# Two adaptive tiles per weight tile in columns 14 to 21, and shift products split between the first two raw tiles

### What does this kernel compute?

```python
c_act = jax.nn.silu(c)
for l in range(DEPTH):                       # DEPTH = 2
    mod = c_act @ w_ada[l] + b_ada[l]        # 1024 x 9216: the "adaptive" weights
    sh1, sc1, g1, sh2, sc2, g2, sh3, sc3, g3 = jnp.split(mod, N_MOD, axis=-1)
    x = x + 0.5 * g1[:, None, :] * swiglu(modulate(x, sh1, sc1), ffn1_gate[l], ffn1_up[l], ffn1_down[l])
    x = x + g2[:, None, :] * token_mix(modulate(x, sh2, sc2), ...)
    x = x + 0.5 * g3[:, None, :] * swiglu(modulate(x, sh3, sc3), ffn2_gate[l], ffn2_up[l], ffn2_down[l])

def modulate(x, shift, scale):
    return rms_norm(x) * (1 + scale[:, None, :]) + shift[:, None, :]
def swiglu(u, w_gate, w_up, w_down):         # 1024 -> 2816 -> 1024
    return (jax.nn.silu(u @ w_gate) * (u @ w_up)) @ w_down
```

### What was edited?

`beside(j)` is 2 for columns 14 to 21 and 1 otherwise: behind each gate and up tile of these columns two adaptive tiles stand instead of one, in the list and on all engines. `first_two` takes each raw tile when its turn comes, computes the first tile's shift products ahead of it, and puts the factor line and the second tile's shift products between the two raw tiles (the factor line stood one eighth of a tile earlier). The shift sums move from the third to the fifth eighth of the second tile, ScalarE's copy of the shift products goes behind the copy of the factor line, and VectorE reads the shift sums one step later.

```diff
--- before.py
+++ after.py
@@ -12,16 +12,22 @@
     return [(a, min(step, n - a)) for a in range(0, n, step)]
 
 
+def beside(j):
+
+    return 2 if 14 <= j < 22 else 1
+
+
 def plan():
 
 
     t, side = [], []
 
-    def fm(name, nk, c):
+    def fm(name, nk, c, beside=1):
         for k0, n in chunks(nk, 8):
             t.append((name, k0, n, c * 128, 128, True))
-            if side:
-                t.append(side.pop(0))
+            for _ in range(beside):
+                if side:
+                    t.append(side.pop(0))
 
     def pair(n0, c0, n1, c1):
         t.append((n0, 0, 8, c0 * 128, 128, True))
@@ -40,9 +46,9 @@
                     if j == 0:
                         pair(g, 0, g, 1)
                 else:
-                    fm(g, 8, j)
+                    fm(g, 8, j, beside(j))
                     if u:
-                        fm(u, 8, j)
+                        fm(u, 8, j, beside(j))
             for m in range(8):
                 for k0, nk in chunks(n, 8):
                     t.append((d, a + k0, nk, m * 128, 128, True))
@@ -488,7 +494,7 @@
             TE.matmul(o, w_hi(i, k), h, start=False, stop=False)
             return TE.matmul(o, w_hi(i, k), l, start=False, stop=last)
 
-        def fm(g, name, nk, c, h, l, key, k0=0, r0=0):
+        def fm(g, name, nk, c, h, l, key, k0=0, r0=0, ada=1):
             o = take(g)
             for a, n in chunks(nk, 8):
                 i = get(name, k0 + a, c * 128)
@@ -497,7 +503,8 @@
                     pe.wait_ge(*s_dve[(*key, r0 + k)])
                     ins = three(o[:, :], i, j, h[:, k, :], l[:, k, :], k == 0, k == nk - 1)
                 ins.then_inc(*s_pe.up(("w", i), ("ps", g)))
-                side()
+                for _ in range(ada):
+                    side()
 
         def tm(g, name, nk, w, per, h, l, key, beside=None):
             os = [take((g, b)) for b in range(4)]
@@ -565,13 +572,14 @@
                 ins = TE.matmul(o[:, 0:128], col("sel", 0, 128)[q4(b), :], r[q4(b), :], start=True, stop=True)
             ins.then_inc(*s_pe.up(("ps", ("r", st))))
 
-        def shift_products(st, o, both):
+        def shift_products(st, i, j):
             pe.wait_ge(*s_dve["shifts", st])
-            for j, i in enumerate(both):
-                for k in range(8):
-                    TE.matmul(o[0:32, sl(j)], shifts[:, k, :], w_lo(i, k), start=k == 0, stop=False)
-                    ins = TE.matmul(o[0:32, sl(j)], shifts[:, k, :], w_hi(i, k), start=False, stop=k == 7)
-            ins.then_inc(*s_pe.up(("ps", ("shift", st))))
+            o = bank(("shift", st))
+            for k in range(8):
+                TE.matmul(o[0:32, sl(j)], shifts[:, k, :], w_lo(i, k), start=k == 0, stop=False)
+                ins = TE.matmul(o[0:32, sl(j)], shifts[:, k, :], w_hi(i, k), start=False, stop=k == 7)
+            if j == 1:
+                ins.then_inc(*s_pe.up(("ps", ("shift", st))))
 
         def shift_sums(st):
             pe.wait_ge(*s_act["shift copied", st])
@@ -582,17 +590,21 @@
         def first_two(st, last, two_tiles, r):
             half = 4 - bank_of[last] // 4 * 4
             row_banks[st] = 4 - half
-            both = [get(n, 0, c * 128) for _, n, c in two_tiles]
             if st in MOD:
-                shift_products(st, take(("shift", st), half), both)
-            for j, ((g, _, _), i) in enumerate(zip(two_tiles, both)):
+                take(("shift", st), half)
+            for j, (g, n, c) in enumerate(two_tiles):
+                i = get(n, 0, c * 128)
+                if st in MOD and j == 0:
+                    shift_products(st, i, 0)
                 o = take(g, half + 2 + j)
                 for k in range(8):
                     if (j, k) == (0, 4):
                         square_sums(st, take(("ms", st), half + 1))
-                    if (j, k) == (0, 7):
+                    if (j, k) == (1, 0):
                         quarter_row(st, r)
-                    if (j, k) == (1, 2) and st in MOD:
+                        if st in MOD:
+                            shift_products(st, i, 1)
+                    if (j, k) == (1, 4) and st in MOD:
                         shift_sums(st)
                     pe.wait_ge(*s_dve["raw", st, k])
                     ins = three(o, i, k, uh[:, k, :], ul[:, k, :], k == 0, k == 7)
@@ -642,9 +654,9 @@
                         side_by_side(((("g", st, 1), g, 1), (("u", st, 1), u, 1)), ("u", st))
                     elif u or jj > 1:
                         key = ("u" if u else "raw", st)
-                        fm(("g", st, jj), g, 8, jj, uh, ul, key)
+                        fm(("g", st, jj), g, 8, jj, uh, ul, key, ada=beside(jj))
                         if u:
-                            fm(("u", st, jj), u, 8, jj, uh, ul, key)
+                            fm(("u", st, jj), u, 8, jj, uh, ul, key, ada=beside(jj))
                 for m in range(8):
                     fm(("d", st, a0, m), d, n, m, fh, fl, ("h", st), a0, a0)
             while tiles.side:
@@ -1090,10 +1102,11 @@
                     SC.activation(crow[:], crow[:], ACT.Silu).then_inc(*s_act.up(("crow", st)))
                 get(n, 8 * g + k, 0)
 
-        def fm(name, nk, c, k0=0, st=None):
+        def fm(name, nk, c, k0=0, st=None, ada=1):
             for a, n in chunks(nk, 8):
                 get(name, k0 + a, c * 128)
-                side(st)
+                for _ in range(ada):
+                    side(st)
 
         def tm(name, nk, per):
             for k0, n in chunks(nk, per):
@@ -1130,9 +1143,6 @@
 
         def first_two(st, names, row_copy):
             (n0, c0), (n1, c1) = names
-            if st in MOD:
-                act.wait_ge(*s_pe["ps", ("shift", st)])
-                SC.activation(tmp[3][0:32, 256:512], bank(("shift", st))[0:32, 0:256], ACT.Copy).then_inc(*s_act.up(("shift copied", st)))
             get(n0, 0, c0 * 128)
             if st == "s":
                 act.wait_ge(*s_dve["fin mean"])
@@ -1144,6 +1154,9 @@
                     *s_act.up(("root", st), frees=("ms", st)))
             act.wait_ge(*s_pe["ps", ("r", st)])
             SC.activation(fours(row_copy), row_of(st), ACT.Copy).then_inc(*s_act.up(("row", st), *row_freed(st)))
+            if st in MOD:
+                act.wait_ge(*s_pe["ps", ("shift", st)])
+                SC.activation(tmp[3][0:32, 256:512], bank(("shift", st))[0:32, 0:256], ACT.Copy).then_inc(*s_act.up(("shift copied", st)))
             get(n1, 0, c1 * 128)
 
         def normed(st):
@@ -1170,7 +1183,7 @@
                     if jj == 1 and u and not first:
                         get(g, 0, 128)
                     elif jj > (0 if u else 1) and not (first and jj < 4):
-                        fm(g, 8, jj, 0, st)
+                        fm(g, 8, jj, 0, st, beside(jj))
                     if not u:
                         act.wait_ge(*s_dve["relu", st, jj])
                         SC.activation(s[:], s[:], ACT.Square).then_inc(*s_act.up(("square", st, jj)))
@@ -1190,7 +1203,7 @@
                     if jj == 1 and not first:
                         get(u, 0, 128)
                     elif jj and not (first and jj < 4):
-                        fm(u, 8, jj, 0, st)
+                        fm(u, 8, jj, 0, st, beside(jj))
                     act.wait_ge(*s_dve["prod", st, jj])
                     if a0:
                         act.wait_ge(*s_pe["ps", ("d", st, a0 - CHUNK_FF, 7)])
@@ -1740,7 +1754,7 @@
                         V.tensor_tensor(ul[:, k - 1, :], tmp[(k - 1) % 4][:], uh[:, k - 1, :].bitcast(F32), SUB).then_inc(*s_dve.up(("u", st, k - 1)))
                 if k == 1:
                     get(n1, 0, c1 * 128)
-                if k == 1 and st in MOD:
+                if k == 2 and st in MOD:
                     dve.wait_ge(*s_pe["ps", ("shift sums", st)])
                     V.tensor_scalar(small[:, 80:82], bank(("shift", st))[:, 256:258], (-0.125 if st[0] == "m" else 1.0) / 16, None, MUL).then_inc(
                         *s_dve.up(("shift sums", st), frees=("shift", st)))
```

### What does the profiler show before the change?

How to read it: one execution, slowest core, us unless ns; L and a number is a source line. 1 busy time by engine, 2 the same in 40 slices (tenths; PEclk the granted TensorE clock), 3 DMA queues, 4 the chain that set the end, 5 groups by cost and what they waited for, 6 DMA issues and landing times. The chain is left out here.

```text
span 3362.0 us, 40911 instructions
## 1 busy us (share of the span) xinstructions
PE 3315.1 (99%) x16752; PEld 2689.0 (80%) x16752; DVE 1800.1 (54%) x3022; ACT 1230.4 (37%) x2073; POOL 245.2 (7%) x218
## 2 busy tenths in 40 slices
PE   8999999999999999999999999999999999999999
PEld 7888887778888788888877888887778777878887
DVE  7666646666565743344666653335463555464433
ACT  3222336644222332223465432224332444233322
POOL 0000210002000200011200010003112000020000
PEclk9999999999999999999999999999999999999999
DMA  7565322123565632323311322323222223132232
GB/s 252 204 214 195 129 79 79 42 79 106 192 227 193 207 95 89 106 82 122 101 39 36 103 91 86 107 84 104 88 72 67 71 85 118 54 110 88 95 108 80
DMA packets 120362, 376.37 MB, mean 112 GB/s; under 512 B 13296, under 2 KB 28272, under 8 KB 120176
## 3 DMA queue, kind: packets, MB, share of 16 engines
q1 hardware_dynamic: 120176, 373.76, 33.8%
HBM read 371.61 MB, written 2.10 MB: 111 GB/s over the span
## 5 line engine op out<-in xcount | busy, mean ns | idle before, releaser
L1656 DVE TENSOR_TENSOR s_wl<-s_raw,s_wh 128x1024 fp32r<-128x1024 f32 (+3 forms) x645 | 709.9, 1101 | 800.7 <-ACT s_wh L1082 800.0
L487 PE MATMUL ps<-s_uh,s_wl 128*128 128x512 f32 x2632 | 1049.2, 399 | 4.9 <-DVE s_wl L1656 3.7
L489 PE MATMUL ps<-s_ul,s_wh 128*128 128x512 f32 x2632 | 1026.6, 390 | 0.0
L488 PE MATMUL ps<-s_uh,s_wh 128*128 128x512 f32 x2632 | 1025.6, 390 | 0.0
L1082 ACT ACTIVATE s_wh<-s_raw 128x1024 fp32r<-128x1024 f32 (+3 forms) x645 | 587.8, 912 | 529.0 <-PE ps L489 365.6
L487 PEld LDWEIGHTS ps<-s_uh,s_wl 128*128 128x128 f32 x2632 | 494.6, 188 | 115.1 <-issue 11.6
L489 PEld LDWEIGHTS ps<-s_ul,s_wh 128*128 128x128 f32 x2632 | 494.4, 188 | 104.9
L488 PEld LDWEIGHTS ps<-s_uh,s_wh 128*128 128x128 f32 x2632 | 495.0, 188 | 99.6 <-issue 2.2
L487 PE MATMUL ps<-s_fh,s_wl 128*128 128x512 f32 x960 | 374.1, 390 | 2.7 <-DVE s_wl L1656 2.7
L489 PE MATMUL ps<-s_fl,s_wh 128*128 128x512 f32 x960 | 373.5, 389 | 0.0
L488 PE MATMUL ps<-s_fh,s_wh 128*128 128x512 f32 x960 | 373.5, 389 | 0.0
(11 more groups left out here) (468 smaller groups left out, 3664.8 us busy)
## 6 DMA issues: line engine op xcount, KB each, us to landing
s_raw<-w SPq DMA_DIRECT2D x616, 512.0 KB, 3.6
s_raw<-w SPq DMA_DIRECT2D x96, 192.0 KB, 2.4
s_raw<-w SPq DMA_DIRECT2D x64, 256.0 KB, 2.6
s_raw<-w SPq DMA_DIRECT2D x19, 128.0 KB, 2.0
s_x<-x SPq DMA_DIRECT2D x4, 512.0 KB, 6.3
out<-s_x SPq DMA_DIRECT2D x8, 256.0 KB, 2.2
s_raw<-w SPq DMA_DIRECT2D x4, 420.0 KB, 4.0
s_crow<-crow SPq DMA_DIRECT2D x2, 512.0 KB, 6.8
```

The lines of the kernel that those rows point to most:

```text
L487: TE.matmul(o, w_lo(i, k), h, start=first, stop=False)
L488: TE.matmul(o, w_hi(i, k), h, start=False, stop=False)
L489: return TE.matmul(o, w_hi(i, k), l, start=False, stop=last)
L1656: V.tensor_tensor(wl[w][:, 0:n], raw[t % NRAW][:, 0:n], wh[w][:, 0:n].bitcast(F32), SUB).then_inc(*s_lo.up(("lo", t)))
```

### How fast was the old version?

| | us |
|---|---|
| median of 3 runs | 3357.75 (3354.54 to 3359.41) |
| the profiled execution | 3363.72 (span 3362.0) |
| PE busy | 3315.1 (99%) |
| DVE busy | 1800.1 (54%) |
| ACT busy | 1230.4 (37%) |
| a full split on DVE (L1656), mean, all widths | 1.101 |
| an adaptive product on DVE (L1665), mean | 1.256 |
| an FFN's product and low part on DVE (L1810, L1686), mean | 0.687, 0.692 |
| PE's waits for the low part ahead of a matmul (L487), whole span | 9.8 in 15 waits |
| PE's waits for the low part ahead of the shift products (L572) | 4.7 in 3 waits |
| PE's waits ahead of the factor line (L565) | 1.5 in 2 waits |

### What was predicted before the run?

TensorE was taken to bound the kernel. From 3357.75 us, less 7.5 (last down phase) and 2 (factor line, shift products), plus 1 (new waits) and 0.5 (shift copy), came about 3350 us, range 3344 to 3356.

### What happened to the run time?

Slower: a run takes 0.88% more time than it did.

The changed kernel takes 3386.49 us (median of 4 runs, 3384.71 to 3388.02), the kernel before in the same comparison 3357.38 us (3354.54 to 3359.41). The ratio is 1.0088, with a 95% interval of 1.0076 to 1.01: 29.1 us slower. The profiled execution of the changed kernel has a span of 3385.8 us.

A forecast was written before the change was run, and what follows sets the result against it.

The forecast's parts named there:

- 7.5 us gained in the last down phase of the second FFN: End of the second FFN: adaptive tiles still mixed in cost 35 matmuls, 7.8 us; moving them earlier returns 7.5 us.
- 2 us by the moved factor line and shift products: Over seven boundaries: TensorE begins after the first raw tile's split alone, factor line gets 0.7 us more; about 2 us returned.
- 0.5 us for the moved shift copy: On ScalarE: the shift copy moves behind the row copy and may give 0.5 us back.
- at most 1 us of new waits: 16 gate and up tiles taking the moved adaptive tiles: VectorE needs about 4.8 of 5.3 us each; at most 1 us added.
- The first FFN, which was taken at nothing: First FFN: its adaptive tiles are nearly used up by its last down phase, so it gains nothing.
- The strongest way to slower: Eight columns of both FFNs: VectorE's serial chain overruns 1 us per column, TensorE's clock falls; near 3366 us; chance of slower 0.05.

### Why was the prediction wrong?

Forecast were 3350 us: 7.5 us gained in the last down phase of the second FFN, 2 us by the moved factor line and shift products, less 0.5 us for the moved shift copy and at most 1 us of new waits. Measured were 3386.49 us against 3357.38, 29.1 us slower (ratio 1.0088, 1.0076 to 1.01).

**Main cause: a round through the ring of five buffers.** A weight tile lands in a raw buffer, ScalarE makes its high part and VectorE its low part (the split), which TensorE waits for; an adaptive tile only lands and is multiplied and summed by VectorE, which frees its buffer. Where two adaptive tiles stand behind each weight tile (the paired columns), the weight tile after the next goes into the buffer of the first adaptive tile, and VectorE reads that adaptive tile only after it has split the next weight tile. Split 1.15 us, product 1.25 us, transfer 3.4 us and high part 1.1 us then follow one another once per weight tile: 6.9 us against TensorE's 5.3. In five windows of 20 us in the second FFN and four in the first TensorE ran 156 matmuls fewer than full stretches of that length hold, 34.6 us. Against the kernel that has the moved factor line and shift products but no pairs (3354.12 us) the changed kernel lost 32.4 us; the 2.2 us between the two figures are not broken down (the last down phase gained a little, and one of the stretches counted had a granted clock of 0.91). The kernel before, at 3357.38 us, lies 3.3 us above the one without pairs, which leaves the 29.1 us measured. Shown by: with the first product moved ahead of the split, all work and transfers the same, the kernel took 3356.37 us (0.9998 of before); with the first product of each pair cut to an eighth it took 3368.15 us; with the second cut by as much, outside the round, 3387.93 us.

**The step that failed: "I expect at most 1 us of new waits".** It rested on the opening stage, which moves three tiles per 5.3 us at 311 GB/s with TensorE at full rate. That showed that bandwidth and VectorE's time suffice, and they nearly do: with the first product ahead of the next split, TensorE ran 83 to 87 of 90 matmuls per 20 us at 254 to 281 GB/s. It did not show that the transfers can start in time. The new waits of TensorE for low parts were 24.5 us. The first FFN, which was taken at nothing because it had little to gain, has ten of the 26 pairs and was short by 12.2 us. The timeline of VectorE in the opening stage of the kernel before has another order:

```profile
31.51 1.22 DVE L1665 CUSTOM_DVE_ANT_0 s_raw<-s_raw,s_crow 128x1024 f32<-128x1024 f32 x1
...
32.90 1.22 DVE L1665 CUSTOM_DVE_ANT_0 s_raw<-s_raw,s_crow 128x1024 f32<-128x1024 f32 x1
...
34.95 1.22 DVE L1656 TENSOR_TENSOR s_wl<-s_raw,s_wh 128x1024 fp32r<-128x1024 f32 x1
...
36.75 1.22 DVE L1665 CUSTOM_DVE_ANT_0 s_raw<-s_raw,s_crow 128x1024 f32<-128x1024 f32 x1
...
40.19 1.22 DVE L1656 TENSOR_TENSOR s_wl<-s_raw,s_wh 128x1024 fp32r<-128x1024 f32 x1
```

There both products stand ahead of the split (that stage splits nothing ahead of its turn), so a buffer is free about 7.5 us before the tile that it takes is split (the first product ends near 32.7, and the next split but one starts at 40.2). Transfer and high part took 4.5 us in the paired columns; if they take as long here, 3 us are to spare (an estimate). In the paired columns the split came as soon as those 4.5 us had passed, with nothing to spare. Three tiles per weight tile moved at 311 GB/s in the one and at 201 to 236 GB/s in the other. The two stretches differ in more than the order of product and split, but the run that changed this order alone shows that it was what cost the time.

**The gain of 7.5 us was for the most part one execution's delay.** The profiled execution took 3363.72 us, the runs of the same kernel 3354.54 to 3359.41; this stood in the table and was not weighed. In a second profile of it (3356.16 us) the waits around the end of the second FFN were 2.1 us instead of 7.0. With the pairs alone, and the product ahead of the split, the kernel took 3358.0 us against 3356.33 (ratio 1.0003, 0.9993 to 1.0012): by the counts of its matmuls about 1.1 us was gained in the last down phase and about 2.4 us lost in the paired columns of the second FFN.

**The strongest way to slower had the wrong cause.** It named VectorE's serial chain, and 3366 us. VectorE was busy 12 to 14 of 20 us and idle ahead of the splits; cutting its work by 1.0 us per weight tile outside the round gained nothing (3387.93 us). Nor did TensorE's clock fall at each wait, as that way had it: the granted clock was 1.00 in eight of the nine windows counted and 0.91 in one. The way named was right only in that the paired columns could cost more than they gave, and 0.05 was a small chance for it.

**The second half** was forecast to give 2 us less 0.5 us, and came near that: with one adaptive tile per weight tile and the moved factor line and shift products alone, the kernel took 3354.12 us against 3356.68 (ratio 0.9992, 0.9982 to 1.0001), so 2.6 us, not quite clear of zero. TensorE's waits ahead of the shift products, 2.2 us in the second profile of the kernel before, are gone in that run's.

The Trainium skill, Perfetto Trace Analysis, Optimization Strategy, says that a gap that repeats on the engine that should be saturated can mean too little memory for the next tile. The trace agrees in kind: TensorE's wait for the low part, 7.5 us in 6 waits from 1100 us on, returned with each weight tile, every 6.9 us. But the remedy here was to free the buffer earlier in VectorE's order (3386.49 us became 3356.37 with the same five buffers); a sixth buffer was not tried.

### What carries over to other kernels?

When tiles are added to a shared ring, walk the order once: which buffer does tile n take, which instruction frees it, and how many of its engine's instructions stand between that one and the first use of tile n. Free time on every engine and free bandwidth do not show it; where one such round must pass for each step, the round of free, transfer, prepare, use has to be shorter than one step of the engine that bounds. Before a gain is sized from one profile, compare that execution with the other runs: what is long there may be a chance delay.

### What did the runs show of the hardware?

An adaptive product on VectorE took 1.22 us alone and 2.31 us when it began while GpSimd added two tiles. The timeline of the kernel with the second half alone, near the end of the second FFN:

```profile
1142.82 1.49 POOL L2395 TENSOR_TENSOR s_acc<-s_acc,s_tmp 128x512 f32<-128x512 f32 x1
1143.08 2.31 DVE L1678 CUSTOM_DVE_ANT_0 s_raw<-s_raw,s_crow 128x1024 f32<-128x1024 f32 x1
...
1146.69 1.22 DVE L1678 CUSTOM_DVE_ANT_0 s_raw<-s_raw,s_crow 128x1024 f32<-128x1024 f32 x1
```

The first of these starts 0.26 us into GpSimd's instruction and takes 1.09 us longer than the second, not far from the 1.23 us that GpSimd still has to run. The Trainium skill, SBUF — State Buffer, SBUF: two separate sides, calls the pair of ports that VectorE shares with GpSimd an exclusive lock, held for a whole instruction by whichever starts first, for a VectorE instruction with two inputs in SBUF against a GpSimd one that reads SBUF; the trace agrees with that. So an adaptive product that begins just behind such a GpSimd addition costs VectorE nearly double; the others beside the square sums took 1.22 us. With the pairs alone, and the product ahead of the split, the adaptive tiles are used up before those square sums and none took over 1.23 us; that kernel was no faster (3358.0 us against 3356.33).

A transfer of 512 KB took 3.4 us from issue to the start of the high part that waited for it, in the round shown; the median landing of such transfers in the paired stretch was 5.1 us, in a like stretch of the kernel before 4.2 us:

```profile
s_raw<-w SPq DMA_DIRECT2D x41, 512.0 KB, 5.1
```

(out<-in, queue, operation, count, size, median us to landing, 1040 to 1140 us of the kernel after.) In the round shown, two more transfers are issued within 2.2 us of the first, while it still moves. That theirs are the longer landings, and why the median rises, is argued from the order and was not tested.
